# Transposes by DMA, scores on 64-row halves of the array, and a fourth weight buffer in a fused decoder layer

## The chip, the cores and the metric

The kernel runs on the 8 cores of one Trainium2 chip, each working on its own half of one of four sequences; nothing is exchanged between the cores. The metric is the device time of the slowest core. The kernel before took 1693.33 us in the median of 3 runs (1692.15 to 1700.11). A time of the changed kernel within 0.5% of that (8.5 us) can't be told from no change.

## The reference

One decoder layer on x of 4 x 8192 x 1024. In short (norms are over the 1024 channels, weights are float32 inputs):

```
h = rmsnorm(x, g_mix);  proj = h @ w_in                 # 1024 -> 2048 columns
q, k, v, u, qm = split(proj, [512, 1024, 1536, 1792])   # 8 heads of 64; pool 256; 4 memory heads of 64
for window, dilation in ((128,1), (512,4), (2048,16)):  # causal, strided, ALiBi bias
    s = q.k * 64**-0.5 + bias;  o = softmax(s) @ v      # per branch, with its log denominator
y_attn = the branches, weighted by softmax of their log denominators
y_pool = (trailing mean of u - u) @ w_pool * pool_scale
y_mem  = softmax(qm.km * 64**-0.5) @ vm                 # km, vm from 256 memory tokens
x = x + concat(y_attn, y_pool, y_mem) @ w_out
h2 = rmsnorm(x, g_ffn);  a = relu(h2 @ w_ff1)           # 1024 -> 4096
x = x + (a*a) @ w_ff2
return rmsnorm(x, g_final)
```

## The kernel before

Each core walks over 12 blocks of 512 tokens. Blocks 0 to 3 only give keys and values for what follows (and the memory's keys and values are made there); blocks 4 to 11 are the core's own. In every own block j there are three stages, and the code is written out in the order in which each engine runs it:

- `stage_B(j)`, the projections: 16 groups of 8 matmuls of 128x512 against four pieces of w_in. Between its groups stand hooks, which finish the second norm of block j-1 (`stage_J_end`) and transpose its result (`stage_J_pe`, hooks 1, 4, 6 and 8) into the tile h2T.
- `slot_mix(j)`: 64 steps. Each takes one group of the squared-ReLU MLP of block j-1 (`ffn_items`, 8 matmuls of 128x512, which read h2T) and one or two items of the attention of block j (`attn_items`). At steps 7, 21, 35 and 49 the normed input of block j+1 is transposed into the tile hT (`stage_A_pe`). Block 4 has no MLP beside its attention, and the MLP of block 11 runs alone at the end.
- `stage_IJ(j)`: the output projection, 8 groups of 8 matmuls, with the residual add and the start of the second norm.

Weights come as pieces of 1 MB in bf16 from a scratch in HBM (wscratch), through `NRING` = 3 buffers (the tiles ring). `ring_issue` puts the next load in SP's queue, at the place in the program where a piece has been used up; `ring_take` hands a piece to TensorE. The scratch in HBM is filled at the start: POOL issues 19 large transfers that convert the float32 weights to bf16 on the way (`conv`), through descriptors in a buffer of `dynamic_dma_scratch_size`; three more pieces, which the projections of blocks 0 to 3 use first, are written back to it by SP.

Attention is cut into batches: 7 per head for 8 heads (five of the dilated branches, two of the local one) and 2 for each of 4 memory heads, 64 per block. The front of a batch (`emit_front`) is 4 score matmuls of 128x128 (one of 128x512 for the memory), an exponential on ScalarE into P, and a product with a mask on VectorE. Its back (`emit_back`) is 4 matmuls of P with the values. One item issues the front of batch i and the back of batch i - lag, with lag 2 (3 in block 4); the score banks in PSUM are 3 (5 in block 4). A head has 64 channels and two heads share 128 partitions, so the queries are kept twice, as QA and QB (and qmA, qmB), with the other head's channels set to zero by the scale, and every score matmul contracts over all 128 partitions.

A transpose (`transpose_to`, line 427) is 8 matmuls with the identity into the one bank tp, and a copy out of it by VectorE (line 430).

Of the kernel before, what the change touches and what calls it, by code (L numbers as in the profile page):

```python
# [19 lines left out]
NRING = 3  # L20
KSLOTS = 5
NTMP = 3
NHB = 3
# [99 lines left out]
def build_nc(n_own=NOWN, debug=False):  # L123
    nc = bass.Bass("TRN2", target_bir_lowering=False, dynamic_dma_scratch_size=8192)
# [26 lines left out]
    with ExitStack() as es:  # L151
# [24 lines left out]
        QB = sb("QB", [128, 4, TOK], BF16)  # L176
        b_Q = Buf("Q")
        qmA = sb("qmA", [128, 2, TOK], BF16)
        qmB = sb("qmB", [128, 2, TOK], BF16)
# [56 lines left out]
        scb = [psum(f"sc{i}", [128, 4, 128], F32) for i in range(3)]  # L236
        b_sc = [Buf(f"sc{i}") for i in range(3)]
        scb = [t_[:] for t_ in scb] + [m_[:].rearrange("p (a b) -> p a b", a=4) for m_ in mm]
        b_sc = b_sc + b_mm
        ob = [psum(f"ob{i}", [128, 4, 128], F32) for i in range(2)]  # L240
        b_ob = [Buf(f"ob{i}") for i in range(2)]
# [190 lines left out]

        def next_tmp():
# [5 lines left out]
        mm_all += [(t_.rearrange("p a b -> p (a b)"), b_) for t_, b_ in zip(scb[:3], b_sc[:3])]  # L439
# [99 lines left out]
        def stage_B(j, ghooks=None):  # L539
# [5 lines left out]
            for ip, pi in enumerate(plist):  # L545
# [5 lines left out]
                for ol in range(4):  # L551
# [11 lines left out]
                    if pi == 0:  # L563
                        T.op("dve", lambda: nc.vector.tensor_scalar(
                            out=QA[:, ol, :].rearrange("p (r c) -> p r c", r=4),
                            in0=m_[:, :].rearrange("p (c r) -> p r c", r=4), scalar1=csm_t[:, 5:6], scalar2=None,
                            op0=ALU.mult),
                            reads=[bm_, b_g], writes=[b_Q])
                        T.op("dve", lambda: nc.vector.tensor_scalar(  # L569
                            out=QB[:, ol, :].rearrange("p (r c) -> p r c", r=4),  # L570
                            in0=m_[:, :].rearrange("p (c r) -> p r c", r=4), scalar1=csm_t[:, 6:7], scalar2=None,
                            op0=ALU.mult),
                            reads=[bm_, b_g], writes=[b_Q])
# [6 lines left out]
                    else:  # L580
# [3 lines left out]
                            in0=m_[:, :].rearrange("p (c r) -> p r c", r=4), scalar1=csm_t[:, 5:6], scalar2=None,  # L584
                            op0=ALU.mult),
                            reads=[bm_, b_g], writes=[b_qm])
                        T.op("dve", lambda: nc.vector.tensor_scalar(
                            out=qmB[:, mp, :].rearrange("p (r c) -> p r c", r=4),
                            in0=m_[:, :].rearrange("p (c r) -> p r c", r=4), scalar1=csm_t[:, 6:7], scalar2=None,
# [506 lines left out]
```

How the kernel before makes its waits and increments, by code:

```python
    def wait(self, e, tok):  # L61
        if tok is None:
            return
        sem, val, prod = tok
        if prod == "pe" and e == "pe":
            return
        key = (e, id(sem))
        if self.waited.get(key, 0) >= val:
            return
        self.waited[key] = val
        self.eng[e].wait_ge(sem, val)
        self.nwaits += 1
# [16 lines left out]
    def op(self, e, fn, reads=(), writes=(), mark=True):  # L89
        self._pre(e, reads, writes)
        ins = fn()
        self.ninst[e] += 1
        if mark:
            self.cnt[e] += 1
            ins.then_inc(self.sem[e], 1)
            tok = (self.sem[e], self.cnt[e], e)
        else:
            tok = (self.sem[e], self.cnt[e] + 1, e)
        self._post(tok, reads, writes)
        return tok
# [1 line left out]
    def dma(self, e, dsem, out, in_, reads=(), writes=(), **kw):  # L102
# [2 lines left out]
        self.ninst[e] += 1  # L105
        dsem.val += 16
        ins.then_inc(dsem.sem, 16)
        tok = (dsem.sem, dsem.val, "dma")
# [14 lines left out]
def build_nc(n_own=NOWN, debug=False):  # L123
# [878 lines left out]
                    mem_phase()  # L1002
        wide["on"] = False
        stage_J_pe(0)
        stage_J_end(NT - 1, 3)
        for tc in range(1, 4):
            stage_J_pe(tc)
        for f in ffn_items(NT - 1, None):
            f()
        for tc in range(NX1):
            nc.sync.wait_ge(out_sem[tc].sem, out_sem[tc].val)
        build_nc.stats = dict(ninst=dict(T.ninst), nwaits=T.nwaits, sbuf_left=nc.sbuf_bytes_remaining)
    return nc
```

## Time and profile before

| what | value |
|---|---|
| time, median of 3 runs | 1693.33 us |
| the profiled execution's own time | 1693.58 us |
| its span on the slowest core (core 1) | 1692.5 us |
| TensorE busy | 1587.7 us, 94% of the span |
| VectorE, ScalarE, GpSimd busy | 59%, 45%, 4% |
| spans of the 8 cores | 1679.9 to 1692.5 us |

All 8 cores stand close together, so core 1 speaks for them. Matmuls overlap in the array: the profile gives one of 128x512 a duration of some 380 ns, while the next starts 216 ns later. What a group of matmuls costs is therefore read from the distance of starts, which the chain of waits shows, and not from durations. The stages of the program stand in time as follows: blocks 0 to 3 and the projections of block 4 until 133 us; the attention of block 4 from 133 to 204; block 5 from 218.5 to 445.2; then one block each 185.9 us; the last MLP from 1556.

### The profile page before, as it was taken

The numbers are of one execution on the slowest core, as the hardware profiler recorded it, in microseconds if no ns is written. First come the engines' busy times: TensorE is split into PE (matmuls) and PEld (weight loads), VectorE is DVE, ScalarE is ACT, GpSimd is POOL, SyncE is SP. The second block draws the span as 40 slices with busy tenths as digits, with TensorE's granted clock in tenths as the row PEclk, the third lists the DMA queues.
The fourth block names the chain that finished last, engine by engine and source line by source line (L and its number), as shares of the span: only waits on it lengthen the run. The fifth ranks groups of instructions, "written<-read, shape, count | busy, mean of one in ns | idle before, by whom it ended". The sixth has DMA issues, their size and how long they took to land.

```text
span 1692.5 us, 30487 instructions; the slowest of 8 cores (1679.9 to 1692.5 us)
## 1 busy us (share of the span) xinstructions
PE 1587.7 (94%) x10320; PEld 853.1 (50%) x10320; DVE 993.8 (59%) x1613; ACT 755.7 (45%) x1481; POOL 59.5 (4%) x103
## 2 busy tenths in 40 slices
PE   4897677899999999999999999999999999999997
PEld 2455433455455545554455545554555545554443
DVE  4557444555766566655676575665675575556344
ACT  3426613355345552546245543555255533555112
POOL 2000000000000000000000000000000010000000
PEclk9999788899999999999999999999999999999999
DMA  9999999963644455433635354435534373245343
GB/s 222 244 181 187 174 163 204 170 181 137 211 132 152 152 204 173 161 139 137 214 122 192 140 211 157 150 113 193 200 130 159 124 246 122 104 147 190 117 154 124
DMA packets 68950, 280.68 MB, mean 166 GB/s; under 512 B 6080, under 2 KB 27840, under 8 KB 46144
## 3 DMA queue, kind: packets, MB, share of 16 engines
q1 hardware_dynamic: 37008, 215.19, 37.6%
q0 software_dynamic: 31792, 63.54, 19.4%
q8 instruction: 87, 1.43, 0.3%
q14 instruction: 63, 0.52, 0.1%
HBM read 278.09 MB, written 39.85 MB: 188 GB/s over the span
## 4 chain that ended last, share of the span: by engine, by line
PE 84%; DMA 8%; DVE 3%; ACT 3%; issue 2%; SPq 0%; ACTq 0%; DVEq 0%; POOL 0%; POOLq 0%
PE mm L450 32%; PE mm L881 25%; PE sc L450 8%; PE ob L706 6%; PE sc L678 6%; DMA ring<-wscratch 6%; PE sc L814 4%; PE tp L427 2%; PE mm L814 1%; DMA ring<-w_in 1%; ACT tmp L403 1%; DVE hb L417 1%; ACT P L680 1%; DMA x<-xh 1%; DVE x L886 0%
## 5 line engine op out<-in xcount | busy, mean ns | idle before, releaser
L450 PE MATMUL mm<-h2T,ring 128*128 128x512 bf16 x2080 | 492.5, 382 | 12.3 <-DMA ring<-wscratch 11.3
L881 PE MATMUL mm<-ring,aT 128*128 128x512 bf16 x2048 | 475.8, 380 | 14.1 <-DMA ring<-wscratch 9.0
L680 ACT ACTIVATE P<-sc 128x512 bf16<-128x512 f32 x487 | 283.3, 595 | 240.2 <-PE sc L678 225.9
L862 DVE TENSOR_TENSOR aT<-tmp 128x512 bf16<-128x512 f32 x256 | 176.9, 691 | 249.5 <-ACT tmp L861 248.5
L450 PEld LDWEIGHTS mm<-h2T,ring 128*128 128x128 bf16 x2080 | 197.1, 99 | 220.9 <-issue 22.0
L881 PEld LDWEIGHTS mm<-ring,aT 128*128 128x128 bf16 x2048 | 192.9, 98 | 224.4 <-issue 27.0
L861 ACT ACTIVATE tmp<-mm 128x512 f32<-128x512 f32 x256 | 153.0, 598 | 326.2 <-PE mm L450 302.2
L886 DVE TENSOR_TENSOR x<-x,mm 128x512 f32<-128x512 f32 x256 | 175.6, 686 | 164.2 <-PE mm L881 159.1
L689 DVE TENSOR_TENSOR P<-P,E 128x512 bf16<-128x512 bf16 x448 | 186.0, 421 | 64.3 <-ACT P L680 62.3
L706 PE MATMUL ob<-P,Vd 128*128 128x128 bf16 x1792 | 177.0, 222 | 14.6 <-DVE P L689 14.4
L403 ACT ACTIVATE tmp<-x 128x1024 bf16<-128x1024 f32 x80 | 84.6, 1058 | 114.8 <-DVE x L819 54.3
L706 PEld LDWEIGHTS ob<-P,Vd 128*128 128x128 bf16 x1792 | 122.0, 100 | 21.9 <-issue 18.5
L450 PE MATMUL sc<-hT,ring 128*128 128x512 bf16 x488 | 112.6, 383 | 9.9 <-DMA ring<-wscratch 9.9
L678 PEld LDWEIGHTS sc<-QB,KT 128*128 128x128 bf16 x856 | 69.2, 110 | 40.6 <-issue 1.4
L537 ACT CAST Vd<-sc 128x512 bf16<-128x512 f32 x26 | 15.2, 586 | 164.2 <-PE sc L450 144.1
L814 PE MATMUL sc<-ring,yT 128*128 128x512 bf16 x384 | 87.8, 386 | 0.0
L678 PEld LDWEIGHTS sc<-QA,KT 128*128 128x128 bf16 x848 | 67.8, 110 | 39.6 <-issue 3.0
L450 PE MATMUL mm<-hT,ring 128*128 128x512 bf16 x344 | 83.5, 389 | 3.7 <-DVE hT L430 2.0
L678 PE MATMUL sc<-QB,KT 128*128 128x128 bf16 x856 | 83.9, 221 | 0.0
L678 PE MATMUL sc<-QA,KT 128*128 128x128 bf16 x848 | 81.7, 221 | 1.9 <-DVE QB L569 1.9
L427 PE MATMUL tp<-ident,hb 128*128 128x128 bf16 x656 | 53.6, 229 | 29.6 <-DVE hb L417 25.3
L450 PEld LDWEIGHTS sc<-hT,ring 128*128 128x128 bf16 x488 | 47.7, 99 | 66.2 <-issue 11.8
(99 smaller groups left out, 1224.3 us busy)
## 6 DMA issues: line engine op xcount, KB each, us to landing
ring<-wscratch SPq DMA_DIRECT2D x173, 1024.0 KB, 6.4
wscratch<-w_ff POOLq DMA_DIRECT2D x16, 1024.0 KB, 139.2
out<-x POOLq DMA_DIRECT2D x32, 512.0 KB, 5.8
x<-xh SPq DMA_DIRECT2D x28, 512.0 KB, 16.2
xa<-xh POOLq DMA_DIRECT2D x20, 512.0 KB, 6.5
x<-xh POOLq DMA_DIRECT2D x20, 512.0 KB, 8.6
Vd<-Vd SPq DMA_DIRECT2D x33, 192.0 KB, 5.9
xa<-xh SPq DMA_DIRECT2D x12, 512.0 KB, 15.5
```

What stands on the lines that cost most here:

```text
L403: T.op("act", lambda: nc.scalar.activation(out=jk[:].bitcast(BF16), in_=src, func=AF.Square, accum_out=ss), reads=[b_src], writes=[bs, bjk])
L427: T.op("pe", lambda: nc.tensor.transpose(tp[:, k * 128:(k + 1) * 128], hb[:, k * 128:(k + 1) * 128], ident[:]), reads=[b_hb, b_id], writes ...
L450: T.op("pe", lambda: nc.tensor.matmul(out_ap, lhsT=l, rhs=r, start=(i == 0), stop=(i == n - 1)), reads=reads, writes=[b_out], mark=(i == n ...
L678: T.op("pe", lambda: nc.tensor.matmul(o2, lhsT=l, rhs=r, start=True, stop=True), reads=bt["qk_reads"], writes=[bs_], mark=(i == n - 1))
L680: T.op("act", lambda: nc.scalar.activation(out=P_[:], in_=s_, func=AF.Exp, bias=bt.get("bias", 0.0)), reads=[bs_], writes=[bP_])
L689: T.op("dve", lambda: nc.vector.tensor_tensor(out=Pv, in0=Pv, in1=m, op=ALU.mult), reads=[bP_, b_E], writes=[bP_])
L706: T.op("pe", lambda: nc.tensor.matmul(oo, lhsT=l, rhs=r_, start=(bt["first"] and i == 0), stop=(bt["last"] and i == n - 1), skip_group_che ...
L814: T.op("pe", lambda: nc.tensor.matmul(m_[:], lhsT=yT[:, k, tc * 128:(tc + 1) * 128], rhs=pk[:, k, :], start=(k == 0), stop=(k == 7)), read ...
L861: T.op("act", lambda: nc.scalar.activation(out=rt[:], in_=m_[:], func=AF.Relu), reads=[bm_], writes=[brt])
L862: T.op("dve", lambda: nc.vector.tensor_tensor(out=aT[:, fl, :], in0=rt[:], in1=rt[:], op=ALU.mult), reads=[brt], writes=[b_aT[fl]])
L881: T.op("pe", lambda: nc.tensor.matmul(m_[:], lhsT=aT[:, fl, tc * 128:(tc + 1) * 128], rhs=rhs, start=(fl == 0), stop=(fl == 7)), reads=[b_ ...
L886: T.op("dve", lambda: nc.vector.tensor_tensor(out=xs, in0=xs, in1=m_[:], op=ALU.add), reads=[bm_], writes=[bx])
```

## The change

Four edits.

1. `dma_transpose_to` (new) does a transpose as one DMA on SP's queue, from the norm's result hb straight into hT or h2T, with a semaphore per hb buffer. It takes the place of the 8 matmuls and the copy for the input of blocks 7 to 11 and for the second norm of blocks 6 to 10: 40 transposes of [128, 1024] in bf16.
2. The second copy of the queries (QB, qmB) is gone. A score matmul reads the 64 partitions of its own head, from keys and from queries alike. Two batches of two heads now go as a pair: their score matmuls alternate, the one on partitions 0 to 63 and into bank sc0, the other on 64 to 127 and into bank sc1, and then come the two exponentials and the two masks. `lag` is gone: the backs of a pair come one pair later, the first in the same item as the next front, the second in an item of its own. There are 2 score banks in place of 3 (4 in block 4) and 3 output banks in place of 2.
3. `NRING` is 4. Block 4's first load is issued before its projections, and four loads in place of three after them.
4. `dynamic_dma_scratch_size` is 4096 in place of 8192.

```diff
-NRING = 3
+NRING = 4
-    nc = bass.Bass("TRN2", target_bir_lowering=False, dynamic_dma_scratch_size=8192)
+    nc = bass.Bass("TRN2", target_bir_lowering=False, dynamic_dma_scratch_size=4096)
...
+        def dma_transpose_to(hb, b_hb, dst3, b_dst):
+            i = [k for k in range(NHB) if b_hbs[k] is b_hb][0]
+            T._pre("sp", [b_hb], [b_dst])
+            ins = nc.sync.dma_start_transpose(out=dst3, in_=hb[:])
...
+            ins.then_inc(tr_sem[i].sem, 16)
+            T._post((tr_sem[i].sem, tr_sem[i].val, "dma"), [b_hb], [b_dst])
...
-            transpose_to(h_, bh_, hd[:, :, c * 128:(c + 1) * 128], b_hd)
+            tr = dma_transpose_to if j >= NHALO + 3 else transpose_to
+            tr(h_, bh_, hd[:, :, c * 128:(c + 1) * 128], b_hd)
...
-                Qz = (QA if hh == 0 else QB)[:, pr, :]
+                p0 = 64 * hh
+                Qz = QA[p0:p0 + 64, pr, :]
...
-                o_ = ob[h % 2]
+                o_ = ob[h % 3]
...
+            def emit_front(bts):
...
+                for i in range(n):
+                    for bt, s_, bs_ in fr:
+                        sec, l, r = bt["qk"][i]
...
+                        T.op("pe", lambda: nc.tensor.matmul(o2, lhsT=l, rhs=r, start=True, stop=True),
+                             reads=bt["qk_reads"], writes=[bs_], mark=(i == n - 1))
+                for bt, s_, bs_ in fr:
+                    P_, bP_ = bt["P"]
+                    T.op("act", lambda: nc.scalar.activation(out=P_[:], in_=s_, func=AF.Exp, bias=bt.get("bias", 0.0)),
+                         reads=[bs_], writes=[bP_])
...
+                def item0(i=i):
                     if i < n:
-                        emit_front(batches[i])
+                        emit_front(pairs[i])
                     flush_post()
-                    if i >= lag:
-                        emit_back(batches[i - lag])
-                items.append(item)
+                    if i >= 1:
+                        emit_back(pairs[i - 1][0])
+
+                def item1(i=i):
+                    flush_post()
+                    if i >= 1:
+                        emit_back(pairs[i - 1][1])
+                items += [item0, item1]
...
-        def stage_J_pe(tc):
+        def stage_J_pe(j, tc):
             h_, bh_ = j_hb.pop(tc)
-            transpose_to(h_, bh_, h2T[:, :, tc * 128:(tc + 1) * 128], b_h2T)
+            tr = dma_transpose_to if NHALO + 2 <= j < NT - 1 else transpose_to
+            tr(h_, bh_, h2T[:, :, tc * 128:(tc + 1) * 128], b_h2T)
...
+                if j == NHALO:
+                    ring_issue()
                 stage_B(j, gh)
...
-                    for _ in range(3):
+                    for _ in range(4):
                         ring_issue()
```

How this moves instructions, at three places. First TensorE near the start of `slot_mix(8)`, from the second group of the MLP on: L450 is such a group, L678 are scores, L706 is the back of a batch. Before:

```order
L450 MATMUL mm0<-h2T,ring1 128x512 x8
L678 MATMUL sc0<-QA,KT 128x128 x4
L706 MATMUL ob0<-P0,Vd4 128x128 x4
L450 MATMUL mm1<-h2T,ring1 128x512 x8
L678 MATMUL sc1<-QA,KT 128x128 x4
L706 MATMUL ob0<-P1,Vd4 128x128 x4
```

And at the same place in the changed kernel, where the lines are L460, L685 and L710:

```order
L460 MATMUL mm0<-h2T,ring0 128x512 x8
L685 MATMUL sc0<-QA,KT 128x128
L685 MATMUL sc1<-QA,KT 128x128
L685 MATMUL sc0<-QA,KT 128x128
L685 MATMUL sc1<-QA,KT 128x128
L685 MATMUL sc0<-QA,KT 128x128
L685 MATMUL sc1<-QA,KT 128x128
L685 MATMUL sc0<-QA,KT 128x128
L685 MATMUL sc1<-QA,KT 128x128
L710 MATMUL ob0<-P0,Vd4 128x128 x4
L460 MATMUL mm1<-h2T,ring0 128x512 x8
L710 MATMUL ob1<-P1,Vd4 128x128 x4
```

The scores of two heads stand together, row by row into two banks, and every pair is followed by work on all 128 rows again.

Second SP's queue around `stage_B(7)`, up to the copies of block 7's values (Vd1); the last three loads ahead of those copies belong to the first three pieces of the projections, the ones before them to the end of block 6. Before:

```order
L104 DMA ring2<-wscratch 128x4096
L104 DMA ring0<-wscratch 128x4096
L104 DMA ring1<-wscratch 128x4096
L104 DMA ring2<-wscratch 128x4096
L104 DMA ring0<-wscratch 128x4096
L104 DMA ring1<-wscratch 128x4096
L104 DMA Vd1<-Vd4 128x1x768 x4
```

Now:

```order
L104 DMA ring0<-wscratch 128x4096
L104 DMA ring1<-wscratch 128x4096
L436 DMA_TRANSPOSE h2T<-hb0 128x8x128
L104 DMA ring2<-wscratch 128x4096
L436 DMA_TRANSPOSE h2T<-hb1 128x8x128
L436 DMA_TRANSPOSE h2T<-hb2 128x8x128
L104 DMA ring3<-wscratch 128x4096
L436 DMA_TRANSPOSE h2T<-hb0 128x8x128
L104 DMA ring0<-wscratch 128x4096
L104 DMA Vd1<-Vd4 128x1x768 x4
```

Four transposes stand between the loads, the last three each behind a load that waits for TensorE to use up a piece.

Third SP's queue around the projections of block 4 (the single Vd1 copy ahead belongs to block 3). Before:

```order
L104 DMA xa1<-xh 128x1024
L104 DMA ring0<-wscratch 128x4096
L104 DMA Vd1<-Vd4 128x1x768 x4
L104 DMA ring1<-wscratch 128x4096
L104 DMA ring2<-wscratch 128x4096
L104 DMA ring0<-wscratch 128x4096
```

Now:

```order
L104 DMA xa1<-xh 128x1024
L104 DMA ring3<-wscratch 128x4096
L104 DMA Vd1<-Vd4 128x1x768 x4
L104 DMA ring0<-wscratch 128x4096
L104 DMA ring1<-wscratch 128x4096
L104 DMA ring2<-wscratch 128x4096
L104 DMA ring3<-wscratch 128x4096
```

One more load goes out before the attention of block 4: of the last two, ring2 and ring3, the second is one that the kernel before issues only after block 4's output projection.

## Rows read from the trace of the kernel before

**Rows 1.** The page: busy time, and 40 slices of granted clock and DMA share.

```profile
PE 1587.7 (94%) x10320; PEld 853.1 (50%) x10320; DVE 993.8 (59%) x1613; ACT 755.7 (45%) x1481; POOL 59.5 (4%) x103
PEclk9999788899999999999999999999999999999999
DMA  9999999963644455433635354435534373245343
```

**Rows 2.** Stretches: length, busy PE, PEld, DVE, ACT, POOL (instructions), clock, DMA, GB/s.

```profile
133.00:204.00 71.00, 44.63 (x502) 35.55 (x500) 44.63 (x92) 55.21 (x104) 3.13 (x4) 0.84 1.03 186
218.50:445.20 226.70, 196.36 (x1242) 103.65 (x1240) 119.49 (x197) 90.40 (x178) 5.72 (x9) 0.93 0.80 178
1007.90:1193.80 185.90, 185.21 (x1236) 100.14 (x1234) 116.39 (x190) 89.64 (x174) 6.35 (x12) 1.00 0.46 163
1193.80:1379.70 185.90, 185.21 (x1236) 100.19 (x1234) 116.37 (x190) 89.72 (x174) 6.87 (x13) 1.00 0.45 156
1556.00:1692.50 136.50, 121.88 (x568) 55.26 (x565) 58.02 (x80) 29.03 (x60) 2.13 (x4) 0.94 0.39 140
```

**Rows 3.** TensorE's waits in 1193 to 1380 us: total, times, longest.

```profile
PE mm L881 <- DVE x L886: 0.6, 1, 0.6
```

**Rows 4.** Chain of waits in 1193.8 to 1379.7: start, us, what.

```profile
1197.27 0.45 PE tp L427 x8
...
1221.05 0.45 PE sc L678 x8
1221.50 1.73 PE mm L450 x8
1223.22 0.22 PE sc L678 x4
1223.45 0.22 PE ob L706 x4
```

**Rows 5.** Timeline of TensorE in 1237 to 1262: start, us, line, operation.

```profile
1239.17 0.39 PE L678 MATMUL sc<-QB,KT 128*128 128x128 bf16 x4
1239.39 0.39 PE L706 MATMUL ob<-P,Vd 128*128 128x128 bf16 x4
```

**Rows 6.** The same stretch, line 678 alone, then line 427: PE, PEld.

```profile
1193.80:1379.70 185.90, 24.51 (x232) 18.73 (x232) 1.00 0.45 156
1193.80:1379.70 185.90, 4.88 (x64) 4.08 (x64) 1.00 0.45 156
```

**Rows 7.** TensorE's waits in 204 to 445 us.

```profile
PE mm L450 <- DMA ring<-wscratch: 11.3, 2, 7.6
PE sc L450 <- DMA ring<-wscratch: 9.1, 1, 9.1
PE mm L881 <- DMA ring<-wscratch: 9.0, 3, 5.3
```

**Rows 8.** DMA issues, whole run: size, median us to landing.

```profile
ring<-wscratch SPq DMA_DIRECT2D x173, 1024.0 KB, 6.4
wscratch<-w_ff POOLq DMA_DIRECT2D x16, 1024.0 KB, 139.2
...
Vd<-Vd SPq DMA_DIRECT2D x33, 192.0 KB, 5.9
```

**Rows 9.** DMA issues in 204 to 345 us.

```profile
ring<-wscratch SPq DMA_DIRECT2D x12, 1024.0 KB, 18.5
```

**Rows 10.** Chain of waits, whole run, around the start of block 5.

```profile
218.47 18.44 DMA ring<-wscratch
```

**Rows 11.** POOL's timeline: its first and last transfer of MLP weights.

```profile
20.06 0.84 POOL L104 DMA_DIRECT2D wscratch<-w_ff  x1 [10.02 <-issue]
...
242.96 0.83 POOL L104 DMA_DIRECT2D wscratch<-w_ff  x1 [9.18 <-issue]
```

**Rows 12.** SP's timeline in 430 to 480: copies of values back to back.

```profile
468.76 3.31 SPq L104 DMA_DIRECT2D Vd<-Vd  x4
```

**Rows 13.** TensorE's longest wait in 133 to 204 us.

```profile
PE ob L706 <- DVE P L689: 14.4, 20, 1.4
```

More of the change, by code:

```diff
@@ L662, in attn_items @@
                                         pv=[(None, vmA[:, kc, v0:v0 + 128], None)],
-                                        pv_reads=[b_vm], obank=mh % 2, first=(kc == 0), last=(kc == 1),
+                                        pv_reads=[b_vm], obank=(8 + mh) % 3, first=(kc == 0), last=(kc == 1),
                                         post=(6 + mh // 2, hh) if kc == 1 else None))
-            def emit_front(bt):
-                si = cnt["sc"] % nsc
-                cnt["sc"] += 1
-                pi = cnt["P"] % NPB
-                cnt["P"] += 1
-                s_, bs_ = scb[si], b_sc[si]
-                P_, bP_ = Pbuf[pi], b_P[pi]
-                n = len(bt["qk"])
-                for i, (sec, l, r) in enumerate(bt["qk"]):
-                    o2 = s_[:, sec, :] if sec is not None else s_.rearrange("p a b -> p (a b)")
-                    if len(r.shape) == 3:
-                        o2 = o2.rearrange("p (a b) -> p a b", a=r.shape[1])
-                    T.op("pe", lambda: nc.tensor.matmul(o2, lhsT=l, rhs=r, start=True, stop=True),
-                         reads=bt["qk_reads"], writes=[bs_], mark=(i == n - 1))
-                T.op("act", lambda: nc.scalar.activation(out=P_[:], in_=s_, func=AF.Exp, bias=bt.get("bias", 0.0)),
-                     reads=[bs_], writes=[bP_])
-                if bt["mask"] is not None:
-                    m = bt["mask"]
-                    Pv = P_[:].rearrange("p (a b) q -> p a b q", a=2) if len(m.shape) == 4 else P_[:]
-                    if bt["meng"] == "pool":
-                        T.op("pool", lambda: nc.gpsimd.tensor_tensor(out=Pv, in0=Pv, in1=m, op=ALU.mult),
-                             reads=[bP_, b_E], writes=[bP_])
-                    else:
@@ new lines, in emit_front @@
+            def emit_front(bts):
+                fr = []
+                for bt in bts:
+                    si = cnt["sc"] % nsc
+                    cnt["sc"] += 1
+                    pi = cnt["P"] % NPB
+                    cnt["P"] += 1
+                    bt["P"] = (Pbuf[pi], b_P[pi])
+                    fr.append((bt, scb[si], b_sc[si]))
+                n = len(bts[0]["qk"])
+                for i in range(n):
+                    for bt, s_, bs_ in fr:
+                        sec, l, r = bt["qk"][i]
+                        o2 = s_[:, sec, :] if sec is not None else s_.rearrange("p a b -> p (a b)")
+                        if len(r.shape) == 3:
+                            o2 = o2.rearrange("p (a b) -> p a b", a=r.shape[1])
+                        T.op("pe", lambda: nc.tensor.matmul(o2, lhsT=l, rhs=r, start=True, stop=True),
[4 more added lines that the diff above has]
+                         reads=[bs_], writes=[bP_])
+                    if bt["mask"] is not None:
+                        m = bt["mask"]
+                        Pv = P_[:].rearrange("p (a b) q -> p a b q", a=2) if len(m.shape) == 4 else P_[:]
@@ L723, in emit_back @@
                     reads=[bo_, brc], writes=[b_yT[ychunk]]))
+            pairs = []
+            for a in range(6):
+                half = 7 if a < 4 else 2
+                base = 14 * a if a < 4 else 56 + 4 * (a - 4)
+                for i in range(half):
+                    pairs.append((batches[base + i], batches[base + half + i]))
             items = []
-            n = len(batches)
-            for i in range(n + lag):
-                def item(i=i):
+            n = len(pairs)
+            for i in range(n + 1):
+                def item0(i=i):
                     if i < n:
-                        emit_front(batches[i])
+                        emit_front(pairs[i])
                     flush_post()
-                    if i >= lag:
-                        emit_back(batches[i - lag])
-                items.append(item)
+                    if i >= 1:
[5 more added lines that the diff above has]
+                items += [item0, item1]
             return items
@@ L913, in slot_mix @@
             first = (j == NHALO)
-            lag = 3 if first else 2
-            at = attn_items(j, lag, 5 if first else 3)
+            at = attn_items(j, 4 if first else 2)
             pool_ops = stage_pool(j)
```

64 lines of the change are left out of this document (28 added, 36 removed).

## The prediction

> **What bounds the kernel now.** I read the page first. TensorE is busy for 94% of the span, and of the 40 slices the 5th to the 8th show it clearly below the full clock, while the DMA engines are full in the first eight and half empty after [rows 1]. So there are two regimes, and the stretches show them [rows 2]. A whole block late in the run takes 185.9 us, at clock 1.00, with the DMA engines at 0.46. Block 5 takes 226.7 us, 40.8 more, at clock 0.93 and DMA 0.80. The attention of block 4 takes 71 us, in which TensorE is busy for 44.6 and ScalarE for 55.2.
>
> Then the waits of TensorE: in a late block they come to 0.6 us [rows 3]. The chain of waits gives the price of each kind of group by the distance to the next start: 1.73 us for 8 matmuls of 512 columns (0.216 each), 0.45 for 8 transposes, 0.22 for 4 scores, 0.22 for 4 matmuls of a back (0.056 each) [rows 4]. A late block has 722 matmuls of 512 columns (128 of projections, 512 of MLP, 64 of output, 16 of memory, 2 of pooling) and 512 of 128 (224 scores, 224 of backs, 64 of transposes): 156.0 + 28.7 = 184.7 us of its 185.9. TensorE's stream is the block; what is taken out of the stream comes off the time, and what other engines save is worth nothing there. VectorE, at 116.4 of 185.9, is far from the bound.
>
> **Transposes by DMA: -18.0 us.** 40 transposes leave TensorE, 8 matmuls each. At 0.45 us per transpose [rows 4] that is 18.0 us, all in blocks 6 to 11, where nothing else waits. Line 427 has 64 matmuls in a late block [rows 6], 3.6 us of it.
>
> What they cost elsewhere: on SP 8 more DMAs in a block, in line with the weight loads. The trace has none like them. For landing, the nearest row is the copy of values from SBUF to SBUF, 192 KB in 5.9 us, and four of them are issued within 3.31 us [rows 8, 12]; by bytes (256 KB against 192) I take 1.1 us of the queue for each. The four for hT have time until the next block. The four for h2T are the tight ones: in SP's queue three stand behind loads that wait for TensorE to free a buffer, and the MLP needs all of h2T when the 16 projection groups are over, at 16 x 1.73 = 27.7 us. The second and third can go at 6.9 us, behind a load (6.4 us [rows 8]), the fourth at 13.8, behind one more. With d of the queue for each, and loads and transposes strictly one after the other, the last is there at 6.9 + 6.4 + 2d + 6.4 + d = 19.7 + 3d, which is 23.0 for d = 1.1. They are hidden with 4.7 us to spare; the cover is gone at d = 2.7.
>
> **Scores on 64 rows: -23 us.** Line 678 has 232 matmuls in a block [rows 6]: 224 x 0.056 + 8 x 0.216 = 14.3 us. If the two of a pair run side by side, each on its half of the rows, half of that goes: 7.1 us in a block. The trace shows no matmul on fewer than 128 rows, so I bound it. From one side: none overlap, and 0 is gained. From the other: all overlap, 7.1. Against it stands what the array may lose each time it goes from whole to halves and back: 32 pairs in a block, two changes each, 64. The lower bound is 0, which is what every change of kind or tile costs in rows 4, where the next group starts at the very end of the one before. The upper bound is that a change waits until the matmuls in flight have come out: four scores take 0.39 us to their end, while the next group begins after 0.22 [rows 5], so 0.17 each, 10.9 us in a block. The bounds of the whole edit are thus -7.1 and +10.9 us per block. I take full overlap, since the halves share no rows and no bank, and a third of the tail, 0.057, for a change: nearer to rows 4 than to the tail, but not 0, because these rows change tiles and not the shape of the array. That makes -7.1 + 3.6 = -3.5 us in a block.
>
> The Trainium skill has a rule that speaks against the edit: TensorEngine Tiling (Array Packing), Key Properties, says that changing the tiling mode, other than changing the tile, drains the engine. No run here shows such a change yet; by that rule the whole tail would be paid, which is the second rival below.
>
> It counts in blocks 6 to 11 and in the second half of block 5, 6.5 blocks: -23 us. In block 4 TensorE waits for the masks [rows 13] and ScalarE is the busiest [rows 2], so there I count 0, for the smaller lag as well; bounds -5 and +10, for what stands behind it is bound by DMA.
>
> **The fourth buffer: -15 us.** All waits for weights lie in block 5: 11.3 + 9.1 + 9.0 = 29.4 us [rows 7]. The second piece of block 5 is issued at 218.47, when block 4's output projection frees a buffer, and takes 18.44 us [rows 10]; now it goes out before the attention of block 4, some 85 us earlier. The 9.1 us go. The other 20.3 are a lack of supply more than of buffers: 12 loads in 141 us [rows 9], one per 11.8 us, with the DMA engines nearly full, where the projections want a piece every 6.9 us and the mixing one every 8.7 (four groups, each with a front and a back: 4 x (1.73 + 0.45)). A deeper ring asks earlier, but makes no bandwidth. I take 9.1 and a third of the rest, 15.9, rounded down; bounds 0 and -40.8, the whole excess of block 5, lost clock included. In late blocks a load lands in 6.4 us and TensorE never waits: 0.
>
> **The rest: 0.** The smaller descriptor buffer: POOL issues the 16 transfers of MLP weights between 20 and 243 us, one in 15 us, and each lands after 139.2 [rows 8, 11], so nine stand in the queue; with half the room, four, and the DMA engines stay full. If they ran dry it would cost up to 10 us. The second query copy and the transposes' copies come off VectorE, which hides both.
>
> **The sum.** The profiled execution took 1693.6 us, 1.1 more than its span, and stands 0.3 above the median. 1693.6 - 18.0 - 23 - 15 = 1637.6, forecast 1638 us.
>
> **The rivals.** *No price for the change of shape* (0.20): rows 4 hold here too, and the scores give 6.5 x 7.1 = 46. With the other terms 1614.6, and 1598 if the buffer brings all of block 5's waits. For it: never a gap at a boundary. Against it: none of these boundaries is of this kind.
>
> *The array empties at each change* (0.12): 64 x 0.17 - 7.1 = +3.8 us per block, +24 in all, and 1693.6 - 18 + 24 - 15 = 1685, on the border of no change. For it: a tail of 0.17 us is there in the rows, three quarters of a group of scores. Against it: TensorE overlaps groups on other tiles without any of it.
>
> *No overlap and no price* (0.10), the change not doing what it says: the pair's matmuls are served one after the other at 0.056 us each. 1693.6 - 18 - 15 = 1660.6.
>
> *The transposes stop up SP's queue* (0.14), on the other side. Place: the four for h2T in the projections of blocks 7 to 11. Price: the MLP starts 19.7 + 3d - 27.7 us late in five blocks. It begins at d = 2.7, eats all other gains at d = 6.4, and at d = 7.9 (the whole landing of the value copy by bytes, 5.9 x 256/192, when none overlaps the next) costs 5 x 15.7 = 78: 1638 + 78 = 1716. For it: the rows show landings of 18.5 us for a load when the queues are full [rows 9], and SP takes everything in order. Against it: in late blocks the DMA engines have half their time free. The Trainium skill, VectorE: DVE Perf Modes, The three transpose paths, gives 1309 ns for a 128x128 tile by DMA; as an estimate from that page d would be 8 x 1.309 = 10.5 us and the time some 1755. No run here shows it so far.
>
> **How the numbers follow.** The forecast itself has 0.44; its own range, 1615 to 1662, covers the change's price between 0.02 and 0.10 us and the buffer's gain between 5 and 25. Faster by over 0.5% (about what a measurement of this kernel can tell from no change), below 1685: 0.44 + 0.20 + 0.10 and a third of the emptying array, 0.04: 0.78. Within 0.5%: its other two thirds and a little of the stopped queue, 0.10. Slower: 0.12. For 8 in 10 the range goes from 1598, where no change is priced, to 1692, which takes in the emptying array and leaves out the stopped queue and a few mishaps.
>
> **What the next profile would show.** Right: a late block of 178 to 180 us; 8 alternating scores in about 0.22 us from start to start, and a gap of some 0.06 on either side; line 427 down to 336 matmuls; no wait for h2T or hT; waits for weights in block 5 about halved. Scores in 0.45 us mean no overlap; a gap of 0.17 at each side, the emptying array. Wrong altogether: TensorE waiting at the first MLP group for a DMA of h2T, 10 us or more in each of five blocks, or the weights of late blocks landing behind transposes, so that TensorE waits there for ring.

## The result, and the profile after

The changed kernel takes 1670.3 us in the median of 4 runs (1666.75 to 1671.43), against 1696.7 of the kernel before on that chip: a ratio of 0.9866, with a 95% interval from 0.9822 to 0.9909. A repeat on another chip gave 1667.1 us, 0.9857 [0.9841, 0.9872]. The change is worth 1.3 to 1.4% where 3.3% was forecast. All ratios leave out executions in which the cores of one die ran longer at a lower granted clock than the others. The profiled execution took 1671.4 us on a span of 1670.2 (core 1, as before), 22.2 us less than before. The time is that of the slowest core; the mean span of the eight cores went from 1685.3 to 1662.1 us.

The page of the changed kernel, busy time, clock and DMA share as in [rows 1]:

```profile
PE 1579.8 (95%) x10000; PEld 770.2 (46%) x10000; DVE 939.7 (56%) x1525; ACT 747.5 (45%) x1481; POOL 59.5 (4%) x103
PEclk9997699999999999999999999999999999999999
DMA  9999999996657485656766484646753483336332
```

TensorE has 320 matmuls less, the 40 transposes, and the dip of its clock is two slices long where it was four. Then the stretches that answer to [rows 2], from the start of one block's projections to the start of the next (length; busy PE, PEld, DVE, ACT, POOL; clock; DMA; GB/s), blocks 5 to 11:

```profile
220.70:421.00 200.30, 190.86 (x1236) 92.75 (x1235) 113.90 (x187) 88.69 (x174) 8.87 (x13) 0.97 0.91 200
421.00:606.00 185.00, 184.13 (x1203) 89.69 (x1202) 111.47 (x183) 88.67 (x174) 4.26 (x8) 1.00 0.59 169
606.00:789.70 183.70, 182.53 (x1172) 87.89 (x1171) 109.01 (x179) 88.63 (x174) 6.34 (x12) 1.00 0.65 176
789.70:979.00 189.30, 185.44 (x1172) 88.46 (x1171) 109.05 (x179) 88.72 (x174) 6.34 (x12) 0.98 0.66 172
979.00:1164.00 185.00, 182.31 (x1171) 87.73 (x1170) 107.98 (x175) 88.80 (x174) 6.35 (x12) 1.00 0.59 177
1164.00:1347.00 183.00, 182.32 (x1173) 87.92 (x1171) 107.91 (x175) 88.69 (x174) 5.84 (x11) 1.00 0.56 172
1347.00:1538.50 191.50, 185.20 (x1171) 88.32 (x1170) 103.30 (x171) 82.60 (x158) 3.71 (x7) 0.98 0.45 150
```

Block 5 is 26 us shorter. The late blocks, forecast at 178 to 180, take 183 to 191.5, and two of them are longer than before the change. The chip has two clock levels, 1.2 and 2.4 GHz; 1.00 is all of the upper one.

To see where, I cut every block at three starts of matmuls: projections (first matmul with hT to first score, so with the first group of the MLP), mixing (to the first matmul of the output projection), output projection. The last takes 13.8 us in every late block, before and after. The rest, in us, means over the 8 cores of each profiled execution:

| kernel | projections of block 5 | 6 | 7 | 8 | 9 | 10 | 11 | mixing of block 5 | mixing, 6 to 10 |
|---|---|---|---|---|---|---|---|---|---|
| before | 45.1 | 31.1 | 31.1 | 31.2 | 31.1 | 31.1 | 31.5 | 161.1 | 140.9 |
| changed | 31.9 | 31.2 | 29.7 | 33.2 | 29.9 | 29.6 | 36.2 | 152.7 | 139.8 |
| four hb buffers | 31.5 | 31.2 | 29.4 | 29.4 | 29.4 | 29.4 | 29.8 | 152.2 | 139.7 |
| norm 2 on TensorE | 31.8 | 31.2 | 31.2 | 31.2 | 31.2 | 31.2 | 31.2 | 151.6 | 139.8 |
| scores on 128 rows | 31.6 | 31.1 | 29.7 | 33.5 | 29.5 | 29.4 | 36.6 | 155.1 | 139.9 |
| three weight buffers | 43.6 | 31.2 | 29.4 | 31.8 | 29.5 | 29.5 | 35.8 | 160.1 | 139.8 |
| halves in turn | 31.5 | 31.2 | 29.5 | 32.3 | 29.9 | 29.7 | 35.9 | 153.3 | 140.1 |
| no DMA transposes | 31.9 | 31.2 | 31.2 | 31.2 | 31.2 | 31.2 | 31.2 | 154.2 | 141.1 |
| all scores on one half | 31.5 | 31.2 | 29.6 | 33.7 | 29.4 | 29.4 | 35.9 | 153.2 | 146.0 |

The first two rows hold the result. Block 5 gives 13.2 + 8.4 = 21.6 us, almost the whole gain. The mixing gives 1.1 in each of five blocks. The projections of blocks 7 to 11, from which four transposes each are gone (1.8 us), add up to 158.6 us, 2.6 more than before, instead of 9 less.

What TensorE waits for now, whole run (total, times, longest). The first row is the setup and blocks 0 to 3, and was there before:

```profile
PE tp L425 <- DVE hb L415: 25.3, 13, 13.7
PE sc L460 <- DVE QA L575: 11.0, 4, 5.6
PE ob L710 <- DVE P L694: 9.6, 15, 1.4
PE mm L897 <- DMA ring<-wscratch: 8.9, 2, 5.1
```

Weights: 8.9 us, where [rows 7] had 29.4. Nothing of h2T or hT among TensorE's waits on DMA, as forecast. But the second row is new: projections wait for a bank that VectorE has yet to copy out. VectorE's own waits in 600 to 1520 us tell why:

```profile
DVE hb L415 <- DMA h2T<-hb: 39.2, 5, 11.3
```

Line 415 is the last step of the norm, which writes one of three hb buffers. Five times, once in the projections of each of blocks 7 to 11 (6.2, 8.8, 7.6, 5.3 and 11.3 us), it waits until a DMA transpose has read the buffer that it is to overwrite. The chain of waits at the start of block 8 (start, us, what):

```profile
790.32 12.52 DMA h2T<-hb
...
802.94 0.06 DVE hb L415
...
804.14 0.69 DVE QA L575
...
804.97 6.50 PE sc L460 x16
```

The norm has four chunks and three buffers. The fourth chunk needs the buffer of the first, whose transpose SP issues at 790.32, right behind two weight loads of 1 MB; it lands after 12.5 us. How long a landing takes goes with what else is in flight: on core 1 the first transposes of blocks 7 to 11, each with two weight loads in flight when it was issued, landed after 9.0 to 14.7 us, and longest in blocks 8 and 11, which lose the most; the third ones, issued with no load in flight, landed after 3.0 to 4.5. SP's queue in that stretch (start, us to the end of the group, operation) has the two loads at the end of its first group:

```profile
776.09 14.13 SPq L104 DMA_DIRECT2D ring<-wscratch  x3
790.32 4.70 SPq L436 DMA_TRANSPOSE h2T<-hb  x1
796.81 1.07 SPq L104 DMA_DIRECT2D ring<-wscratch  x1
802.92 5.07 SPq L436 DMA_TRANSPOSE h2T<-hb  x2
```

VectorE sits idle for 8.80 us before that norm, and the copies of the queries stand behind it (VectorE's timeline):

```profile
793.45 0.69 DVE L575 TENSOR_SCALAR QA<-mm 128x512 bf16<-128x512 f32 x1 [0.97 <-PE mm L460]
802.94 1.29 DVE L415 SCALAR_TENSOR_TENSOR hb<-x,stat,gb_ffn 128x1024 bf16<-128x1024 f32 x1 [8.80 <-DMA h2T<-hb]
804.14 1.48 DVE L575 TENSOR_SCALAR QA<-sc 128x512 bf16<-128x512 f32 x2
```

TensorE fills the free banks, then waits 3.1 us for one. When it goes on, it is slow for a while, which the stretch behind the wait shows:

```profile
804.90:811.50 6.60, 6.53 (x17) 2.39 (x18) 3.63 (x6) 0.00 (x0) 0.00 (x0) 0.55 0.70 146
811.50:825.20 13.70, 13.70 (x64) 6.42 (x62) 3.58 (x7) 2.34 (x4) 0.00 (x0) 1.00 0.82 203
```

The granted clock is 0.55, near the lower level, after a wait of 3 us, and the 16 matmuls of the chain take 6.50 us where 16 others take 3.45. Together 3.07 + 3.05 = 6.1 us, and these projections are 6.2 us longer than the 29.35 that their 136 matmuls need at 0.216 from start to start. On core 1 the losses of blocks 7 to 11 are 0.8, 6.2, 2.1, 0.1 and 8.7 us, 17.9 in all; 11.0 are waits, and most of the rest is the clock behind the two long ones.

The scores. TensorE's timeline in block 11 (start, us, line, operation):

```profile
1419.14 1.89 PE L460 MATMUL mm<-h2T,ring 128*128 128x512 bf16 x8
1420.87 0.39 PE L710 MATMUL ob<-P,Vd 128*128 128x128 bf16 x4
1421.09 1.89 PE L460 MATMUL mm<-h2T,ring 128*128 128x512 bf16 x8
1422.91 0.41 PE L685 MATMUL sc<-QA,KT 64*128 64x128 bf16 x8
1423.26 0.40 PE L710 MATMUL ob<-P,Vd 128*128 128x128 bf16 x4
1423.49 0.81 PE L460 MATMUL mm<-h2T,ring 128*128 128x512 bf16 x3
```

Distances of starts, without a change of shape: 8 wide matmuls to the next group 1.73, a back of 4 to the next 0.22. With one: 8 wide ones to the scores 1.82, the 8 scores to the back 0.35, that back to the next 0.23. Eight scores on 128 rows took 0.45 [rows 4]; now they cost 0.35 + 0.09 + 0.01 = 0.45. Single starts, which the trace has behind these grouped rows, sort it out: the two of a pair start 3 to 4 ns apart, so four pairs take what four single ones did, 0.22 less than eight; against it stand 96 ns before the first score, 27 more between the first two pairs, and on the way back 96 and 10: 229 ns. The overlap is real, and the change of shape eats it. That it costs something agrees with the Trainium skill, TensorEngine Tiling (Array Packing), Key Properties, which says that a change of tiling mode drains the engine and gives no figure.

### The profile page after: what moved, and what is told of

The parts are those of the page before. It is cut to its first block, busy times and chain, and to the rows that moved or that the text cites. A ratio compares the mean times of both kernels' runs of the same rounds, so it can differ in the third digit from the quotient of the medians.

```text
span 1670.2 us, 29980 instructions; the slowest of 8 cores (1652.5 to 1670.2 us)
## 1 busy us (share of the span) xinstructions
PE 1579.8 (95%) x10000; PEld 770.2 (46%) x10000; DVE 939.7 (56%) x1525; ACT 747.5 (45%) x1481; POOL 59.5 (4%) x103
## 2 busy tenths in 40 slices
DMA packets 111188, 291.13 MB, mean 174 GB/s; under 512 B 48320, under 2 KB 70080, under 8 KB 88384
## 3 DMA queue, kind: packets, MB, share of 16 engines
q1 hardware_dynamic: 79248, 225.68, 45.5%
q0 software_dynamic: 31792, 63.54, 20.5%
## 4 chain that ended last, share of the span: by engine, by line
PE 82%; DMA 7%; DVE 4%; ACT 3%; issue 3%; SPq 1%; ACTq 0%; DVEq 0%; POOL 0%; POOLq 0%
PE mm L460 29%; PE mm L897 26%; PE ob L710 8%; PE sc L460 6%; PE sc L685 4%; PE sc L830 3%; DMA ring<-wscratch 3%; PE ob L460 2%; DMA h2T<-hb 2%; PE ob L830 2%; PE mm L830 2%; DMA ring<-w_in 1%; PE tp L425 1%; ACT tmp L401 1%; ACT P L689 1%
## 5 line engine op out<-in xcount | busy, mean ns | idle before, releaser
L460 PE MATMUL mm<-h2T,ring 128*128 128x512 bf16 x2080 | 488.7, 380 | 2.3 <-ACT yT L792 1.2
L689 ACT ACTIVATE P<-sc 128x512 bf16<-128x512 f32 x480 | 260.3, 597 | 238.6 <-PE sc L685 232.6
L460 PEld LDWEIGHTS mm<-h2T,ring 128*128 128x128 bf16 x2080 | 195.1, 98 | 206.4 <-issue 8.8
L710 PE MATMUL ob<-P,Vd 128*128 128x128 bf16 x1792 | 177.4, 228 | 14.5 <-DVE P L694 9.6
L710 PEld LDWEIGHTS ob<-P,Vd 128*128 128x128 bf16 x1792 | 121.6, 101 | 82.9 <-issue 23.3
L401 ACT ACTIVATE tmp<-x 128x1024 bf16<-128x1024 f32 x80 | 84.5, 1056 | 118.7 <-DVE x L835 53.5
L460 PE MATMUL sc<-hT,ring 128*128 128x512 bf16 x352 | 83.7, 390 | 11.0 <-DVE QA L575 11.0
L685 PEld LDWEIGHTS sc<-QA,KT 64*128 64x128 bf16 x1680 | 53.7, 110 | 78.3 <-issue 75.6
L685 PE MATMUL sc<-QA,KT 64*128 64x128 bf16 x1680 | 88.4, 226 | 1.0 <-DVE QA L575 1.0
L460 PE MATMUL mm<-hT,ring 128*128 128x512 bf16 x344 | 81.0, 386 | 2.0 <-DVE hT L428 2.0
L725 DVE TENSOR_TENSOR yT<-ob,tmp 64x512 bf16<-64x512 f32 x96 | 65.9, 686 | 12.7 <-ACT tmp L721 10.5
L548 ACT CAST Vd<-sc 128x512 bf16<-128x512 f32 x15 | 8.8, 586 | 141.5 <-PE sc L460 125.2
L719 ACT ACTIVATE tmp<-ob 64x512 f32<-64x512 f32 x96 | 56.7, 591 | 19.5 <-PE ob L710 17.6
L721 ACT ACTIVATE tmp<-tmp 64x512 f32<-64x512 f32 x96 | 60.4, 629 | 9.4 <-ACT tmp L719 0.7
L415 DVE SCALAR_TENSOR_TENSOR hb<-x,stat,gb_ffn 128x1024 bf16<-128x1024 f32 x32 | 40.9, 1279 | 39.3 <-DMA h2T<-hb 39.2
L460 PEld LDWEIGHTS sc<-hT,ring 128*128 128x128 bf16 x352 | 34.7, 100 | 54.6 <-issue 16.2
```

The costliest lines, as they stand in the source:

```text
L401: T.op("act", lambda: nc.scalar.activation(out=jk[:].bitcast(BF16), in_=src, func=AF.Square, accum_out=ss), reads=[b_src], writes=[bs, bjk])
L460: T.op("pe", lambda: nc.tensor.matmul(out_ap, lhsT=l, rhs=r, start=(i == 0), stop=(i == n - 1)), reads=reads, writes=[b_out], mark=(i == n ...
L685: T.op("pe", lambda: nc.tensor.matmul(o2, lhsT=l, rhs=r, start=True, stop=True), reads=bt["qk_reads"], writes=[bs_], mark=(i == n - 1))
L689: T.op("act", lambda: nc.scalar.activation(out=P_[:], in_=s_, func=AF.Exp, bias=bt.get("bias", 0.0)), reads=[bs_], writes=[bP_])
L710: T.op("pe", lambda: nc.tensor.matmul(oo, lhsT=l, rhs=r_, start=(bt["first"] and i == 0), stop=(bt["last"] and i == n - 1), skip_group_che ...
L725: "dve", lambda: nc.vector.tensor_tensor(out=yT[lo:lo + 64, ychunk, :], in0=of[lo:lo + 64, :], in1=rc[lo:lo + 64, :], op=ALU.mult),
```

## The experiments

Each is the changed kernel with the edit shown; `...` marks where an edit is cut. Ratios are to the kernel before, on the same chip, with 95% intervals; the stages are in the table above.

**Four hb buffers.**

```diff
-NHB = 3
+NHB = 4
```

> A fourth hb buffer (2 KB per partition) and nothing else. Theory: in the projections of blocks 7 to 11 VectorE stops because the norm of the fourth chunk needs the hb buffer that the first chunk's transpose still reads, and that DMA lands late. With four buffers nothing has to come back: the five stretches from the end of the output projection to the first score take 29.4 to 30 us each instead of 29.5 to 38.1, some 15 to 18 us less in all, and the time is 1653 to 1658. Rival: the transposes are late in any case, and the wait only moves to the first MLP group, which then waits for h2T: no change, 1668 to 1674.

1661.6 us in the median, 0.9826 [0.9795, 0.9858]. That misses the 1653 to 1658 expected, and the interval overlaps the change's own, so the time alone doesn't show the cure. The expectation had taken the loss from core 1, which loses 17.9 us; the mean of the cores loses 11.6 (below). The mean span of the eight cores does show it: 1661.0 to 1663.7 us in the four executions of the change, 1650.6 to 1656.9 in the four here. The projections of blocks 7 to 10 all take 29.4 us, those of block 11 29.8. The wait for QA is gone, and the chain of waits at the start of block 8 holds TensorE alone:

```profile
790.28 3.45 PE mm L460 x16
793.73 3.45 PE sc L460 x16
```

while SP's queue shows that the first transpose is no earlier and the second still goes out 11.5 us after it:

```profile
790.84 5.05 SPq L436 DMA_TRANSPOSE h2T<-hb  x1
797.27 0.93 SPq L104 DMA_DIRECT2D ring<-wscratch  x1
802.31 4.69 SPq L436 DMA_TRANSPOSE h2T<-hb  x2
```

So the transposes are slow in either kernel (the first one here lands after 11.4 us), and it is the buffer that they hold, not h2T, that cost time.

**First transposes ahead of the loads**, with three hb buffers. The transposes of chunks 0 to 2 are issued inside the output projection, before its two loads, and hT and h2T are tracked by chunk:

```diff
+                            if NHALO + 2 <= j < NT - 1:
+                                stage_J_pe(j, tc - 1)
...
-        b_h2T = Buf("h2T")
+        b_h2T = [Buf(f"h2T{i}") for i in range(4)]
...
```

> Three hb buffers as in the changed kernel, but the transposes of the second norm's first three chunks are issued inside the output projection, ahead of the two weight loads, and each 128-column slice of h2T and hT has its own dependence, so one transpose need not wait for the one before. Theory: what stopped VectorE is the time at which the first transpose lands; now it lands before the fourth norm, and the projections of blocks 7 to 11 take 29.4 us each, the time 1652 to 1658, as with a fourth hb buffer. Rival (any DMA that reads hb holds it too long for three buffers): still 31 us or more on average, 1663 to 1671.

1659.8 us, 0.9817 [0.9798, 0.9837], the best measured, just above the 1652 to 1658 expected; the mean span of the cores is 1651.5 to 1653.8 us. SP's queue now has the transposes first:

```profile
784.42 9.06 SPq L436 DMA_TRANSPOSE h2T<-hb  x3
793.63 1.64 SPq L104 DMA_DIRECT2D ring<-wscratch  x2
795.42 4.31 SPq L436 DMA_TRANSPOSE h2T<-hb  x1
```

and the projections of blocks 7 to 11 take 29.4 to 29.8 us. The same loss is cured from the other end: the first transpose's place behind the loads and the number of buffers make the wait together.

**Norm 2 back on TensorE.** The 20 transposes of h2T are matmuls again, those of hT stay on DMA:

```diff
-            tr = dma_transpose_to if NHALO + 2 <= j < NT - 1 else transpose_to
-            tr(h_, bh_, h2T[:, :, tc * 128:(tc + 1) * 128], b_h2T)
+            transpose_to(h_, bh_, h2T[:, :, tc * 128:(tc + 1) * 128], b_h2T)
```

> The 20 transposes of the second norm are back on TensorE, those of the blocks' input stay on DMA. Theory (the hb buffer's return is what costs): the projections of blocks 7 to 11 take 31.1 us each as before the change, so 5 x 1.8 = 9 us come on and some 18 go: 1660 to 1664. Rival (the projections are longer for another reason, as the pairs or the narrower set of banks): 1.8 us each come on, 1678 to 1682.

1666.4 us, 0.9870 [0.9845, 0.9894]: level with the change, and above the 1660 to 1664 expected, which again took core 1's loss for all. As built, these 20 transposes by DMA bring nothing; the projections take 31.2 us five times, and the waits for QA are gone.

**No DMA transposes**, all 40 on TensorE:

```diff
-            tr = dma_transpose_to if j >= NHALO + 3 else transpose_to
-            tr(h_, bh_, hd[:, :, c * 128:(c + 1) * 128], b_hd)
+            transpose_to(h_, bh_, hd[:, :, c * 128:(c + 1) * 128], b_hd)
```

(and the same for the second norm)

> No transposes by DMA; the pairs, the fourth weight buffer and the smaller descriptor buffer as changed. Theory: 20 transposes come back into the mixing slots and 20 into the projections, 0.45 us each: late mixing slots 139.8 + 1.8 = 141.6 us, projections 31.1, and the time 1665 to 1673, as the changed kernel: its DMA transposes lost in waiting what they saved. If the mixing slot comes to more than the 140.9 of the kernel before, the pairs cost some 0.7 us per block. Rival (the DMA transposes slow the mixing slots by their traffic, so taking them away costs nothing there): mixing slots at 139.8 or below and 1655 to 1662.

1672.0 us, 0.9893 [0.9878, 0.9907]. The mixing takes 141.1 us, 1.3 more than with the change, so four transposes of hT on DMA save 1.3 us of the 1.8 that their matmuls take. Most of the other 0.5 is waiting that moves in around the memory's backs, near the end of the mixing. By single starts TensorE loses 0.55 us there in a block of the changed kernel and 0.11 in this one (means of the cores, blocks 6 to 10). An MLP group waits there for ScalarE: from 600 us on five times and 1.1 us in all on core 1 of the changed kernel, once and 0.2 us on core 7 of this one. Against before, with the same transposes, the mixing is 0.2 us longer: that is the whole edit of the scores, pairs and halves, in its block.

**Scores on 128 rows** again. Each score matmul contracts over all 128 partitions:

```diff
-                Qz = QA[p0:p0 + 64, pr, :]
+                Qz = QA[:, pr, :]
```

(and the same for the keys and the memory's queries and keys)

> Scores contract over all 128 rows again, with the pairs, their order and the single query copy as they are, so that each score is the sum of two heads' (the separation of heads is left out). Theory: a change of the array's shape costs so much (229 ns for the two of a pair, read from the starts) that it eats what the side by side brings (224 ns): time within 5 us of the changed kernel, 1666 to 1676, and a late mixing slot of 139.5 to 140.5 us. Rival (the overlap is worth its 7.1 us per block and the rest was lost elsewhere): 1671 + 40 = 1711.

1666.7 us, 0.9869 [0.9847, 0.9891], mixing 139.9 against 139.8. Halves or whole make no difference to the time. With 128 rows throughout, no gap stands before or after the scores: 1.73 us from the wide group to them, 0.44 for the eight.

```profile
1418.55 1.89 PE L460 MATMUL mm<-h2T,ring 128*128 128x512 bf16 x8
1420.28 0.61 PE L685 MATMUL sc<-QA,KT 128*128 128x128 bf16 x8
1420.72 0.39 PE L710 MATMUL ob<-P,Vd 128*128 128x128 bf16 x4
```

**All scores on one half.** Every score on partitions 0 to 63, so no two can run side by side:

```diff
-                p0 = 64 * hh
+                p0 = 0
```

(and the same for the memory's heads)

> All scores on partitions 0 to 63: the shape changes stay, but the two of a pair share their rows and can't run side by side (each odd head gets the scores of the even head beside it, so the separation of heads is left out). Theory: overlap and change of shape are two equal prices, 224 and 229 ns per pair; here the second is paid without the first, so a late mixing slot takes 139.8 + 28 x 0.224 + 4 x 0.216 = 147 us and the time is 1712 to 1724. Rival (64-row matmuls gain nothing by being side by side, and the shape change is free): 140 us, 1666 to 1674.

The profiled execution took 1709.1 us, and there is no ratio for one execution. The mixing takes 146.0 us, 6.2 more than with the change, a little under the 147 expected, and the timeline shows the eight scores at 0.56 us from start to start (1444.01 to 1444.57), against 0.35:

```profile
1442.18 1.89 PE L897 MATMUL mm<-ring,aT 128*128 128x512 bf16 x7
1444.01 0.64 PE L685 MATMUL sc<-QA,KT 64*128 64x128 bf16 x8
1444.57 0.40 PE L710 MATMUL ob<-P,Vd 128*128 128x128 bf16 x4
```

So the overlap is worth 6.2 us in a block, near the 7.1 of the forecast. Neither this run nor the one on 128 rows overlaps anything, and only this one changes shape: 146.0 - 139.9 = 6.1 us is what the changes cost. From the whole edit, 0.2 longer in its block, it is 6.4. That is 0.10 for each of the 64 changes. The gaps are there without any overlap: 311 ns from the last wide matmul's start to the first score's, 148 from the last score's to the back's.

**Halves in turn.** The four scores of the first head are issued before the four of the second:

```diff
-                for i in range(n):
-                    for bt, s_, bs_ in fr:
+                for bt, s_, bs_ in fr:
+                    for i in range(n):
```

> The same 64-row scores, but the matmuls of a pair one batch after the other, so that four of the upper half follow four of the lower. Theory: side by side comes only from alternating, so 8 matmuls take 8 x 56 ns = 448 ns again, and the change of shape is paid as well: 7 us more per block, late mixing slot 146 to 147.5 us, time 1712 to 1725. Rival (the array runs ahead over the halves whatever the order): mixing slot 140 us, time as the changed kernel.

1669.5 us (2 runs), 0.9875 [0.9855, 0.9895], mixing 140.1. I had expected the overlap to go with the alternation; it stays, and the eight scores take 0.36 us (below). The trace also shows their order: two of the eight update a semaphore, in the program the fourth and the eighth, and they are the seventh and the eighth to start in 219 of 222 such groups on core 0. So the second head's scores start before the first head's are through.

```profile
1421.51 0.42 PE L685 MATMUL sc<-QA,KT 64*128 64x128 bf16 x8
1421.87 0.40 PE L710 MATMUL ob<-P,Vd 128*128 128x128 bf16 x4
```

**Three weight buffers**, with the loads at their old places:

```diff
-NRING = 4
+NRING = 3
...
-                if own and j > NHALO:
+                if own and (j > NHALO or ip == 0):
                     ring_issue()
...
-                if j == NHALO:
-                    ring_issue()
...
-                    for _ in range(4):
+                    for _ in range(3):
                         ring_issue()
```

> Three weight buffers, with the loads at their old places; all else as changed. Theory: the fourth buffer is what shortened block 5: its projections go from 31 back to 45 to 48 us, and the time to 1686 to 1696. In late blocks the transposes in SP's queue may now delay a weight load as well (up to 2 us each). Rival (the smaller descriptor buffer did it, by leaving the weight loads a larger share of the DMA engines): block 5 stays within 5 us of the changed kernel, 1668 to 1678.

1686.8 us, 0.9979 [0.9968, 0.9991]: 1.1 to 1.2% above the change, 19 to 21 us; block 5's projections and mixing together are 19.1 us longer, which is all of it. TensorE's waits there, on its slowest core:

```profile
PE mm L460 <- DMA ring<-wscratch: 10.5, 3, 6.8
PE ob L460 <- DMA ring<-wscratch: 8.6, 1, 8.6
PE mm L897 <- DMA ring<-wscratch: 6.4, 1, 6.4
```

25.5 us against 8.9. The fourth buffer, together with the earlier loads that it makes room for, is nearly the whole of what the change as built brings; no run takes the two apart.

**The larger descriptor buffer** on top of the three weight buffers:

```diff
-dynamic_dma_scratch_size=4096
+dynamic_dma_scratch_size=8192
```

> Three weight buffers as in the run before, and the descriptor buffer back at 8192; against that run it shows the descriptor buffer alone. Theory: the DMA engines are full either way, so the smaller buffer changes nothing: block 5's projections 42 to 46 us, time within 5 us of the run with three buffers (0.9979 of the kernel before). Rival (a shorter queue of conversions leaves the weight loads more): block 5 is 8 us or more longer than there, and the time at or above that of the kernel before.

1688.9 us, 0.9981 [0.9968, 0.9994]: the same as with the small one. The median landing of the MLP weights does change, here and in the run with the small buffer:

```profile
wscratch<-w_ff POOLq DMA_DIRECT2D x16, 1024.0 KB, 140.0
```

```profile
wscratch<-w_ff POOLq DMA_DIRECT2D x16, 1024.0 KB, 61.2
```

**Both cures and eight more transposes**: four hb buffers, transposes ahead of the loads, and the DMA used one block earlier:

```diff
-            tr = dma_transpose_to if j >= NHALO + 3 else transpose_to
+            tr = dma_transpose_to if j >= NHALO + 2 else transpose_to
...
```

> Four hb buffers, own dependences for each slice, early transposes, and 8 transposes more by DMA: the input of block 6 and the second norm of block 5. Theory: the projections of block 6 go from 31.2 to 29.4 us and the others stay there; the mixing slot of block 5 gains 1.3 us at most, or loses, since its DMA engines are full: 1650 to 1657. Rival (the transposes stand in line with the conversions and with late weight loads in block 5): block 5 longer by 5 us or more, 1658 to 1665.

1665.8 us, 0.9847 [0.9831, 0.9863], outside the 1650 to 1657 expected. It was also expected to stand 1.2 to 1.9% below the repeat of the change on the same chip, and stands 0.1% below (0.9857). In the profiled execution the projections of block 6 fall to 29.4 us as hoped, and the mixing of block 5 takes 155.9, against 151.6 to 155.1 in the other kernels with four weight buffers. That the transposes there delay weights which are late already would explain 1 to 4 us; it is not shown. And this execution took 1656.3 us, where the four others took 1663.4 to 1666.1, so its profile doesn't show where the rest of the gain went. In the mean of the cores this kernel stands 5 us below the repeat (1655.5 against 1660.6).

## Why the prediction was wrong

The direction was right, the size was not: 22 us of the 56 forecast came in the profiled executions. By its own steps:

- **"-7.1 + 3.6 = -3.5 us in a block"** is the step that failed most. The overlap was sized well (6.2 measured), the price of a change of shape was not: 0.057 us was taken, a third of the tail of 0.17, and the runs show 0.10 (from the mixing times) to 0.115 (from single starts), about two thirds. At that price the two halves of the term cancel: 23 us of the forecast's excess of 33. The bounds, 0 and 0.17, held the value; choosing near to [rows 4], which show no change of shape, was a guess towards the good side. It was the case between the forecast and the rival of the emptying array.
- **"They are hidden with 4.7 us to spare"** failed too, as a price put at nothing. The step asked who reads h2T, and there it was right: the MLP never waits. It didn't ask who waits for hb. With the transpose on TensorE a hb buffer was free when its matmuls had run; by DMA it is held until the transfer lands, 12.5 us in the chain above, and the next norm waits for it. The loss is 9 + 2.6 = 11.6 us in the mean over the cores, and the projections get it back with either cure (147.6 and 147.7 us for the five, against 158.6). The rival of the stopped queue had the right place, the projections of blocks 7 to 11, the wrong resource, and a price of 78 us where 11.6 came.
- **"-18.0 us"** for the transposes: TensorE saves 1.8 in each projection once nothing waits (31.2 to 29.4), but 1.3 of 1.8 in the mixing, where some 0.4 goes into waits around the memory's batches.
- **The queue's share, d = 1.1**, stands at the low end of what the runs allow and didn't matter. The hardware queue's packets take 41.3 to 45.5% of the span in the kernels with these 40 transposes (45.5 in the changed one, 43.2 in its repeat), 37.6 before and 39.4 with none by DMA: 45 to 125 us for 40, or 1.1 to 3.1 each. What counted was the landing, one transpose at a time.
- **The fourth buffer, -15**: right in kind, and too small by 4 to 6 us. The waits fell by 20.5 us, more than the 9.1 and a third of the rest that were granted; the limit by supply was weaker than thought, for block 5's DMA share rose from 0.80 to 0.91 and its traffic from 178 to 200 GB/s. (Not all waits for weights lay in block 5, as the prediction had it: 1.5 us more stood in later blocks of the kernel before.)
- **The rest, 0**: right for the descriptor buffer and the query copy; block 4's mixing went from 67.2 to 68.4 us, inside the bounds given.
- **A slip in the first rival:** 1598 is 1600 by its own rows, 1614.6 less the 14.4 us by which 29.4 exceeds 15. It changes nothing in the account.

The sum closes: +23 (scores), +15 (transposes: 5 x -1.1 in the mixing and +2.6 in the projections, -2.9 of -18) and -5 (buffer) is the 33 us between 1638 and 1671. The forecast's range for 8 in 10, 1598 to 1692, held 1670.3, but by its width: two of the three large terms were wrong, and the buffer's extra 5 us, which the sum had not counted on, hid part of it. What stays open is the cause of the 0.10 us: the traces show the gap before the first score and after the last, not what fills it.

## What to carry to other kernels

When a copy or transpose moves from an engine to a DMA, list who waits for its source to be free as well as who reads its result: the buffer is held until landing, behind whatever the queue holds, and one more buffer or a place ahead of the loads is the cheap cure. Before splitting small matmuls over halves of the rows, set the price of a change of shape against the saving of one stretch: here one round trip costs as much as eight scores of 128 columns save. As an estimate from these numbers, two pairs in a row would come out ahead by some 0.2 us for each round trip; no run tried it. Where a price is known only between 0 and a tail, a value near 0 needs a row that shows a change of the same kind; here there was none. And read a loss on all cores before forecasting its cure: core 1 lost 17.9 us, the mean of the cores 11.6.

## What was not expected of the hardware

- A round trip from 128 rows to 64-row halves and back cost 229 ns (96 + 27 on the way in, 96 + 10 on the way out), with nothing else waiting.
- Matmuls on different halves ran side by side in either order of the program that was tried. The Trainium skill, TensorE: Matmul & The Clock Gate, Part 2 (Step-by-step), says that matmuls stay in program order; this trace doesn't agree. With the four of one half issued before the four of the other, the eight still started in pairs, 13 to 15 ns within a pair and some 42 to the next, where two of one half start 56 apart; and the fourth in the program was the seventh to start.
- A wait of 3.1 us in an otherwise full stream was followed by 6.6 us at a granted clock of 0.55, near the lower level, so the wait cost twice its length.
- A DMA transpose of [128, 1024] from SBUF to SBUF landed after a median of 5.2 us for h2T and 9.4 for hT, after 3.0 with no load in flight and after up to 14.7 behind two loads of 1 MB. It adds 1056 packets under 512 bytes to the page's count (48320 - 6080 over 40). The Trainium skill, VectorE: DVE Perf Modes, The three transpose paths, gives 1309 ns for a tile of 128x128; eight of them one after the other would be 10.5 us as an estimate from that page, and the 3.0 us landing measured here for all eight doesn't bear that out.
